# Where VectorE does three weight rests in a hybrid encoder layer: one later at the head, two operations earlier in the last round

## The edit

Two edits, both in VectorE's list. At the head the rest of the first scan tile's weight was made between the last sum of squares and the evacuations of B's second chunk; now it comes after these and after the last `inverse`. In the last round the subtraction that makes branch C's `y_lo` and the weight rest of tile `x + 7` stood behind the round; now they stand in it, behind the last tap and before `finish_y(6)`. No operation is added or removed.

```diff
         inverse(1)
         sum_squares(2)
-        split_until(TI["x", 0])
         evac_long(B0, 1)
         evac_long(B1, 1)
         inverse(2)
+        split_until(TI["x", 0])
         evac_long(B0, 2)
         evac_long(B1, 2)
...
                 if i < 3:
                     ssm_tap(2 + n, i)
+                if last and i == 3:
+                    eng.wait_ge(yhi_c, 1)
+                    eng.tensor_tensor(y_lo[:, N_A + N_B:N_Y, :], y_c[:], y_hi[:, N_A + N_B:N_Y, :].bitcast(F32),
+                                      ALU.subtract).then_inc(ylo_c, 1)
+                    split_until(x + 7)
                 if i == (1 if t[0] in HALO else 3):
                     finish_y(n - 1)
...
         n = N_B - 1
         x = TI[("x", n)]
-        eng.wait_ge(yhi_c, 1)
-        eng.tensor_tensor(y_lo[:, N_A + N_B:N_Y, :], y_c[:], y_hi[:, N_A + N_B:N_Y, :].bitcast(F32), ALU.subtract).then_inc(ylo_c, 1)
         split_until(x + 8)
         expand(n, 0)
         split_until(OUT0)
```

## The computation

```python
def rmsnorm(x, g):
    y = x * lax.rsqrt(jnp.mean(x * x, axis=-1, keepdims=True) + NORM_EPS)
    return y * g
def hybrid_mixer(h, w_in, w_out, ...):
    proj = jnp.einsum('bld,dn->bln', h, w_in)
    (a_b, a_c, a_x, a_z, b_z, b_x, b_bm, b_cm, b_dt, c_a, c_g, c_z) = jnp.split(proj, IN_SPLITS, axis=-1)
    y_a = a_b * causal_dwconv(a_c * a_x, conv_a_w) * jax.nn.silu(a_z)
    xbc = jax.nn.silu(causal_dwconv(jnp.concatenate([b_x, b_bm, b_cm], axis=-1), ssm_conv_w, ssm_conv_b))
    xs, bs, cs = jnp.split(xbc, [D_B, D_B + SSM_GROUPS * SSM_STATE], axis=-1)
    y_b = ssd_scan(xs, bs, cs, b_dt, dt_bias, a_log, d_skip)
    y_b = rmsnorm(y_b * jax.nn.silu(b_z), ssm_norm_g)
    u = layernorm(causal_dwconv(c_a * jax.nn.sigmoid(c_g), conf_conv_w, conf_conv_b), conf_ln_g, conf_ln_b)
    y_c = jax.nn.silu(u) * jax.nn.silu(c_z)
    y = jnp.concatenate([y_a, y_b, y_c], axis=-1)
    return jnp.einsum('blm,md->bld', y, w_out)
# h = h + rmsnorm(hybrid_mixer(rmsnorm(h, pre_g)), post_g)
```

## The kernel as it stood

| what | value |
|---|---|
| time, median of 3 runs (lowest, highest) | 266.2 us (265.21, 269.27) |
| profiled execution, its own time | 263.61 us |
| span of that execution, slowest core | 261.9 us (cores 261.2 to 261.9) |
| TensorE (PE) busy | 252.3 us, 96% of the span |
| VectorE (DVE) busy | 217.8 us, 83% |
| ScalarE (ACT) busy | 141.6 us, 54% |
| GpSimd (POOL) busy | 17.8 us, 7% |
| weight rests of line 1089 on VectorE | 42, 51.0 us, 1,237 ns each |
| mean granted clock of TensorE on the eight cores | 0.993 to 0.998 |

### Its profile

How to read it: one execution, slowest core, us unless ns; L and a number is a source line. 1 busy time by engine, 2 the same in 40 slices (tenths; PEclk the granted TensorE clock), 3 DMA queues, 4 the chain that set the end, 5 groups by cost and what they waited for, 6 DMA issues and landing times.

```text
span 261.9 us, 4410 instructions; the slowest of 8 cores (261.2 to 261.9 us)
## 1 busy us (share of the span) xinstructions
PE 252.3 (96%) x1689; PEld 236.7 (90%) x1689; DVE 217.8 (83%) x440; ACT 141.6 (54%) x223; POOL 17.8 (7%) x27
## 2 busy tenths in 40 slices
PE   7899999999999999999999999999999999999990
PEld 7779789999999999999999989999998998888880
DVE  3669975997999967897598799979998975899973
ACT  4669944754697531301214345155285848497852
POOL 3000000000000000000000000000420000022713
PEclk9999999999999999999999999999999999999997
DMA  6999625205600570275067048037217407999922
GB/s 174 285 312 349 208 83 158 85 0 174 202 27 3 167 208 29 67 184 152 0 180 223 2 118 252 33 93 236 74 46 224 135 3 205 304 306 331 295 86 80
DMA packets 11652, 39.87 MB, mean 152 GB/s; under 512 B 1264, under 2 KB 2032, under 8 KB 11632
## 3 DMA queue, kind: packets, MB, share of 16 engines
q1 hardware_dynamic: 11488, 39.54, 49.9%
q10 hardware_dynamic: 144, 0.07, 0.1%
HBM read 39.07 MB, written 0.52 MB: 151 GB/s over the span
## 4 chain that ended last, share of the span: by engine, by line
PE 68%; DVE 14%; ACT 8%; DMA 4%; SPq 2%; issue 2%; DVEq 0%; ACTq 0%
PE ps L712 11%; PE ps L711 11%; PE ps L710 11%; PE ps L760 11%; DVE w_lo L1089 6%; PE ps L930 5%; DMA x_in<-x_chunk 4%; PE ps L775 4%; PE ps L774 4%; PE ps L776 4%; PE ps L916 3%; ACT x_in L448 3%; ACT h_hi L440 2%; DVE x_in L1108 1%; PE ps L948 1%
## 5 line engine op out<-in xcount | busy, mean ns | idle before, releaser
L710 PE MATMUL ps<-h_hi,w_hi 128*128 128x346 f32 (+3 forms) x224 | 75.2, 336 | 0.0
L712 PE MATMUL ps<-h_hi,w_lo 128*128 128x346 f32 (+3 forms) x224 | 72.9, 325 | 0.0
L711 PE MATMUL ps<-h_lo,w_hi 128*128 128x346 f32 (+3 forms) x224 | 72.7, 325 | 0.0
L1089 DVE TENSOR_TENSOR w_lo<-w_raw,w_hi 128x1024 fp32r<-128x1024 f32 x42 | 51.0, 1237 | 4.6 <-ACT w_hi L431 4.6
L431 ACT ACTIVATE w_hi<-w_raw 128x1024 fp32r<-128x1024 f32 x42 | 42.5, 1047 | 3.0 <-DMA w_raw<-w_tiles 2.8
L710 PEld LDWEIGHTS ps<-h_hi,w_hi 128*128 128x128 f32 x224 | 42.2, 188 | 1.3 <-DVE h_lo L1097 0.9
L711 PEld LDWEIGHTS ps<-h_lo,w_hi 128*128 128x128 f32 x224 | 42.2, 188 | 0.3
L712 PEld LDWEIGHTS ps<-h_hi,w_lo 128*128 128x128 f32 x224 | 42.1, 188 | 0.4
L515 ACT ACTIVATE xs<-xr,prm 128x694 f32<-128x694 f32 (+1 forms) x16 | 13.1, 821 | 50.7 <-DVE xr L1133 50.7
L760 PE MATMUL ps<-h_own,w_raw 128*128 128x130 f32 (+2 forms) x288 | 37.3, 285 | 0.5 <-DVE xr L1133 0.5
L760 PEld LDWEIGHTS ps<-h_own,w_raw 128*128 128x128 f32 x288 | 35.8, 190 | 0.6 <-issue 0.6
(11 more groups left out here) (187 smaller groups left out, 375.5 us busy)
## 6 DMA issues: line engine op xcount, KB each, us to landing
w_raw<-w_tiles SPq DMA_DIRECT2D x61, 512.0 KB, 5.5
x_in<-x_chunk SPq DMA_DIRECT2D x2, 940.0 KB, 14.2
x_in<-x_chunk SPq DMA_DIRECT2D x2, 684.0 KB, 10.5
more_raw<-w_tiles SPq DMA_DIRECT2D x2, 512.0 KB, 7.7
x_in<-x_chunk SPq DMA_DIRECT2D x4, 228.0 KB, 7.2
w_raw<-w_tiles SPq DMA_DIRECT2D x2, 256.0 KB, 7.9
pg<-post_g SPq DMA_DIRECT2D x1, 512.0 KB, 9.5
x_tm<-x_own SPq DMA_DIRECT2D x1, 512.0 KB, 10.3
```

Source lines behind the costliest of these rows:

```text
L710: mm(dst, hi, h_hi[:, k, a:a + w], start=(k == 0), stop=False)
L711: mm(dst, hi, h_lo[:, k, a:a + w], start=False, stop=False)
L712: last = mm(dst, lo, h_hi[:, k, a:a + w], start=False, stop=(k == KD - 1))
L1089: eng.tensor_tensor(halves("lo", s), halves("raw", s), halves("hi", s).bitcast(F32), ALU.subtract).then_inc(wlo_dve, 1)
```

## Measured

Run time stayed within half a per cent, down by 0.47%.

| | before | after |
|---|---|---|
| time, median of 10 runs (lowest, highest) | 265.45 us (264.22, 269.27) | 263.60 us (263.07, 265.01) |
| ratio, 95% interval | | 0.9953, 0.9930 to 0.9976 |
| spans of the eight cores in the profiled execution | 261.2 to 261.9 us, mean 261.6 | 259.9 to 262.7 us, mean 261.0 |

The ratio is a gain of 1.25 us (265.45 x 0.0047), with an interval of 0.64 to 1.86 us. The table's medians lie 1.85 us apart, more than the ratio gives; the text goes by the ratio. Left out of the ratios and counts are executions in which a pair of cores or a whole die runs at a clearly lower clock for most of the time, and any other that takes over 1.5% more than the fastest of its kernel.

A forecast was written before the change was run, and what follows sets the result against it. TensorE, busy in 96% of the span, was taken to set the time, so only waits that the change touches could pay. 266.2 - 0.5 (head) + 0 (last round) = 265.7 us, range 264.6 to 267.2.

The forecast's parts named there:

- the 0.5 us go: Head: with the weight rest moved back, VectorE's evacuations end ahead of TensorE, removing its 0.5 us wait before C's first halo tile.
- The start of the sum: The time before the change, 266.2 us, from which the forecast took off 0.5 us and 0.
- The last round: Last round: subtraction and weight rest move into VectorE's 1.99 us wait, but it then waits for TensorE's turns; counted 0.
- The strongest way to slower: Last round: moved operations overrun their gap, holding finish_y and the z gates by their full 1.9 us; about 268.1 us.

## Looking back

### Why the prediction was wrong

The prediction was 265.7 us with a range of 264.6 to 267.2 us; the measured median is 263.60 us, a gain of 1.25 us (0.64 to 1.86) on 265.45 us.

**The main cause of the gain is TensorE's wait at the head for VectorE's evacuation of B's second chunk.** TensorE's next tile, the halo tile, needs the PSUM banks out of which VectorE takes those products, and VectorE made a weight rest first. With the head edit alone the ratio is 0.9954, with the whole change 0.9953. The time from the first statistics matmul to the first matmul of the halo tile fell from a mean of 1.52 us to 0.77 us, and with the weight rest computed twice ahead of the evacuations it rose to 2.76 us. What TensorE does behind it takes 214.7 us on all eight cores before and on six of the eight after; the other two wait for weight rests in the output tiles.

**The place was right, the size was not.** The prediction said that "the 0.5 us go". That is the wait of one core, core 1, as the list of waits gives it, and on core 1 the time from the first statistics matmul to the halo tile did shrink by no more than 0.55 us (1.40 to 0.85 us). On the eight cores of the same profile that list has 0.5, 0.5, 0.6, 1.0, 0.3, 1.0, 0.2 and 0.8 us. That is a mean of 0.6 us. Measured from start to start, from the first statistics matmul to the first halo matmul, the stretch shrank by 0.75 us on the mean and by 1.15 us on core 3. The cores differ because TensorE reaches the place at 38.6 to 39.9 us, not in step with VectorE. The time is that of the slowest core, and any of the eight can be it. This is the term of the sum that was mis-sized: 0.5 us, measured 0.75 us.

**A term was missing: the clock behind the wait.** The prediction took the wait as all that it costs. With only the last-round edit two profiled cores, both with a 1.98 us stretch, lost the full clock as the wait ended: on one of them it was granted at 0.59 and 0.56 from 41 to 45 us, and the 16 matmuls of the halo tile took 3.53 us in place of 2.04 us. That this comes from the wait is shown by the kernel with the weight rest computed twice: with TensorE idle in the wait the clock fell behind it on 5 and on 4 of eight profiled cores; with the wait filled with matmuls, and no shorter, on none of eight. The mean granted clock was low (under 0.99) in 15 of 24 core-executions (one core in one execution) idle and in 5 of 64 filled. The times, 1.20% and 0.70% above before, go the same way, but their intervals overlap (0.37 to 2.03% and 0.36 to 1.04%). In the set with the most runs the kernel before was low in 28 of 168 core-executions and such a core was the slowest in 16 of 21 executions, while the three runs with the head edit together had 1 of 240. The mean of all core spans fell by 1.04 us (261.94 to 260.90 us). It splits into 0.7 us that the cores that are not low gained (261.58 to 260.9 us), and 0.36 us for 28 of 168 at 2.2 us each (263.76 against 261.58 us); that the two add up to the whole lies in the way they are taken, and is no test. Nor does all of the 0.36 us have to come from this wait: the clock also fell at a second place, between 11 and 18 us, on six profiled cores in four kernels, two of these cores with both edits in. How often it happens isn't constant: 4 of 112 and 3 of 104 in two other sessions. In the comparison that gave the 1.25 us the spans of before weren't recorded, so it is argued from the other sets of runs, and not shown, that its last 0.5 us come from there.

The Trainium skill, "TensorE: Matmul & The Clock Gate", Part 1, says of this clock that "the default state is throttled, and activity releases the throttle", and names 2.4 and 1.2 GHz as its two states. At the wait the traces agree: the clock is granted at 1.00 on cores that didn't fall and at 0.50 in a fall, and filling the wait with matmuls kept it at 1.00. The start of the trace does not show it: on core 1 before, 1.00 is granted already ahead of TensorE's first matmul at 1.73 us.

**The start of the sum was off.** It began at 266.2 us, the median of three runs of which one was 269.27 us. Ten runs gave 265.45 us. By the same reasoning from there the forecast would have been 264.95 us, still 1.35 us over what was measured. Of these, 0.75 us is the gain that the sum lacked (1.25 against 0.5 us); the other 0.6 us is the difference between the two medians' distance, 1.85 us, and the gain that the ratio gives.

**The last round was right.** The prediction counted 0 for the second edit: the moved subtraction and weight rest would fit into the 1.99 us gap, and VectorE would wait for TensorE's turns instead. It did, 1.52 us ahead of one turn where it had not waited, and with this edit alone the ratio was 0.9988 (0.9949 to 1.0026).

**The strongest way to slower didn't come about.** It was that the two moved operations would overrun their gap in the last round and hold up the finishing of the previous tile's output, for about 268.1 us. VectorE was done with them and idled another 0.25 us for the y products, so they held nothing back.

### What to carry to other kernels

A wait of the engine that sets the time can be worth more than its row on one core: read it on all cores, from start to start, and ask what the idle time does to TensorE's clock behind it. When a helper engine has work that unblocks TensorE and work that isn't needed yet, the first goes first, even where the second seems to cost just a microsecond. Work moved from one gap of an engine that isn't the bottleneck into an earlier gap gives nothing, unless something waits for it.

### What the runs showed of the hardware

Behind a wait of 1.0 to 2.2 us TensorE's granted clock was at one half on some cores and not on others with the same wait. In the first profile with the weight rest computed twice, four cores lost 1.7 us by it and one 4.9 us; with the last-round edit alone the halo tile took 1.5 and 1.7 us longer on two cores. None of the 32 profiled cores fell there whose wait was filled with matmuls. At the other place, among TensorE's first products of weights, the clock went to one half at 11.4 to 12.4 us on six profiled cores in four kernels and stayed there for 3.6 or 7.0 us; what decides which core falls is not shown. The halved stretch on core 0 of the kernel with the rest computed twice:

```profile
38.00:41.00 3.00, 1.56 (x14) 1.44 (x13) 2.63 (x6) 0.41 (x2) 0.00 (x0) 1.00 0.48 160
41.00:43.00 2.00, 2.00 (x14) 2.00 (x14) 0.00 (x0) 0.00 (x0) 0.00 (x0) 0.67 0.06 23
43.00:45.00 2.00, 2.00 (x13) 2.00 (x11) 0.01 (x1) 0.67 (x2) 0.00 (x0) 0.50 0.13 16
45.00:47.00 2.00, 2.00 (x20) 2.00 (x20) 1.91 (x4) 1.97 (x3) 0.00 (x0) 0.97 0.69 246
```

TensorE is busy in all of the second and third window, so a busy share of 100% hides the loss; the number of instructions (14 and 13, against 20 to 23) and the granted clock show it.
